# Combine weights as three bf16 parts, sorted rows in four loads, and four transfers at other times

## The edit

- The four combine weights of a row are carried as three bf16 parts (value, rest, rest of the rest; 12 numbers, so a sorted row is 1036 wide). GpSimd makes the parts before the scatter. They are transposed in bf16, and a matmul with a 12-row selector `sel12` adds them up as it broadcasts.
- The 512 sorted rows of a tile come in four loads of 128 rows with a semaphore each. In a layer's first tile the gate/up weights from the second expert on are issued after the fourth of these has landed.
- `p` and `w_ple` are loaded during the last expert tile, to buffers free by then; the gathered rows have 6 buffers in place of 8.
- The four parts of x are read back two branch chunks apart; the last weight conversion of a layer is issued in attention unit 6 rather than at the start of unit 7.

```diff
--- before.py
+++ after.py
...
         ident_b = sb("ident_b", [128, 128], BF16)
-        ones_b = sb("ones_b", [128, 128], BF16)
+        sel12 = sb("sel12", [12, 4], BF16)
         eps_t = sb("eps_t", [128, 1], F32)
...
         comb = TFa[:, 3, 256:512].rearrange("p (t c) -> p t c", c=16)
+        cw, cw_rest = RB[:, :, 0:4], RB[:, :, 4:8]
         OH = TB1f[:, 256:320].rearrange("p (t c) -> p t c", c=4)
...
         hrow_f = yTff[:, 0:NT * HC // 2].rearrange("p (t c) -> p t c", c=HC // 2)
-        hcomb = hrow_f[:, :, 512:516]
+        hcomb = hrow[:, :, 1024:1036].rearrange("p t (s c) -> p t s c", s=3)
         hTs = [yTf[:, 4096 * i:4096 * (i + 1)].rearrange("p (k s) -> p k s", k=8) for i in range(2)]
         ACT4 = [yTf[:, 8192 + 4096 * i:8192 + 4096 * (i + 1)].rearrange("p (c s) -> p c s", c=8) for i in range(2)]
-        hs = yTf[:, 16512:16512 + 4 * HC].rearrange("p (t c) -> p t c", c=HC)
-        hs_f = yTff[:, 8256:8256 + 2 * HC].rearrange("p (t c) -> p t c", c=HC // 2)
-        hs_comb = hs_f[:, :, 512:516]
-        combT = yTff[0:4, 10320:10832]
+        hs = yTf[:, 16576:16576 + 4 * HC].rearrange("p (t c) -> p t c", c=HC)
+        hs_f = yTff[:, 8288:8288 + 2 * HC].rearrange("p (t c) -> p t c", c=HC // 2)
+        hs_comb = hs[:, :, 1024:1036]
+        combT = yTf[0:12, 20720:21232]
         YS = [PRf[:, 0:1024], PRf[:, 1024:2048], yTff[:, 10832:11856]]
-        SQN = yTf[:, 16512:17536]
-        yg = [yTff[:, 1024 * i:1024 * (i + 1)] for i in range(8)]
+        SQN = yTf[:, 16576:17600]
+        yg = [yTff[:, 1024 * i:1024 * (i + 1)] for i in range(NY)]
         hTf = hT[:].rearrange("p k s -> p (k s)")
...
         WD = [R16[:, 2048 * i:2048 * (i + 1)].rearrange("p (f d) -> p f d", f=2) for i in range(4)]
-        PB = R16[:, 0:4096].rearrange("p (t c) -> p t c", t=NT)
+        PB = hTf[:, 12288:16384].rearrange("p (t c) -> p t c", t=NT)
         PT = R16[:, 4096:8192].rearrange("p (k s) -> p k s", k=2)
-        WP = PR[:].rearrange("p a c -> p (a c)")[:, 0:2048].rearrange("p (k d) -> p k d", k=2)
+        WP = yTf[:, 12288:14336].rearrange("p (k d) -> p k d", k=2)
 
...
                         pooling_load(e, li, 2)
-                    weights_convert(e, li, u)
+                    if u < 7:
+                        weights_convert(e, li, u)
                     if u in (3, 4):
...
                     decay_v_pool(e, li, u, 3)
+                if u == 6 and i == 20:
+                    weights_convert(e, li, 7)
                 for g in groups_done(u, i - 4):
...
             for i in range(4):
+                e.wait_ge(*gate_mm.at(li, 8 + 8 * i))
                 e.dma_start(out=x_sb[:, 4 * i:4 * i + 4, :], in_=src[:, 4 * i:4 * i + 4, :]).then_inc(*x_back[i].dma(li))
...
             e.wait_ge(*r_dve.at(li, "comb"))
-            e.tensor_reduce(hcomb, comb.rearrange("p t (g x) -> p t x g", g=4), AX.X, ALU.add).then_inc(*r_dve.up(li, "hcomb"))
+            e.tensor_reduce(cw, comb.rearrange("p t (g x) -> p t x g", g=4), AX.X, ALU.add).then_inc(*r_dve.up(li, "cw"))
 
...
 
+        def combine_parts_pool(e, li):
+            e.wait_ge(*r_dve.at(li, "cw"))
+            e.tensor_copy(hcomb[:, :, 0, :], cw).then_inc(*r_pool.up(li, 0))
+            e.wait_ge(*r_pool.at(li, 0))
+            e.tensor_tensor(cw_rest, cw, hcomb[:, :, 0, :], ALU.subtract).then_inc(*r_pool.up(li, 1))
+            e.wait_ge(*r_pool.at(li, 1))
+            e.tensor_copy(hcomb[:, :, 1, :], cw_rest).then_inc(*r_pool.up(li, 2))
+            e.wait_ge(*r_pool.at(li, 2))
+            e.tensor_tensor(hcomb[:, :, 2, :], cw_rest, hcomb[:, :, 1, :], ALU.subtract).then_inc(*r_pool.up(li, 3))
+
         def expert_pool(e, li):
...
                 e.wait_ge(*zero_store.at())
+            combine_parts_pool(e, li)
+            e.wait_ge(*r_pool.at(li, 3))
             e.wait_ge(*r_dve.at(li, "widx"))
...
                     n = 4 * j + e4
+                    if n == 1:
+                        e.wait_ge(*hs_load[3].at(li, 0))
                     if n >= 6:
...
 
+        def sorted_sp(e, li, j):
+            for tt in range(4):
+                e.dma_start(out=hs_f[:, tt, :], in_=h_s[512 * j + 128 * tt:512 * j + 128 * (tt + 1)]).then_inc(*hs_load[tt].dma(li, j))
+
         def expert_sp(e, li):
...
                 if j == 0:
-                    e.dma_start(out=hs_f, in_=h_s[0:512].rearrange("(t p) c -> p t c", p=128)).then_inc(*hs_load.dma(li, 0))
+                    sorted_sp(e, li, 0)
                 if j + 1 < NJ:
                     e.wait_ge(*ct_mm.at(li, j))
-                    e.dma_start(out=hs_f, in_=h_s[512 * (j + 1):512 * (j + 2)].rearrange("(t p) c -> p t c", p=128)).then_inc(*hs_load.dma(li, j + 1))
+                    sorted_sp(e, li, j + 1)
                 for tt in range(4):
...
         def sorted_pe(e, li, j):
-            e.wait_ge(*hs_load.at(li, j))
             if j >= 2:
...
             for tt in range(4):
+                e.wait_ge(*hs_load[tt].at(li, j))
                 if tt >= 2:
...
             for tt in range(4):
-                ins = e.transpose(pb[6][0:4, tt * 128:(tt + 1) * 128], hs_comb[:, tt, :], ident_f[:])
+                ins = e.transpose(pbb(6)[0:12, tt * 128:(tt + 1) * 128], hs_comb[:, tt, :], ident_b[:])
             ins.then_inc(*ct_mm.up(li, j))
...
             e.wait_ge(*ct_mm.at(li, j))
-            e.copy(combT, pb[6][0:4, :]).then_inc(*ct_act.up(li, j))
+            e.copy(combT, pbb(6)[0:12, 0:512]).then_inc(*ct_act.up(li, j))
 
...
                         e.wait_ge(*cb_act.at(li, n - 1))
-                    e.matmul(pb[7], ident_f[0:4, e4:e4 + 1].to_broadcast([4, 128]), combT, start=True, stop=True).then_inc(*cb_mm.up(li, n))
+                    e.matmul(pb[7], sel12[:, e4:e4 + 1].to_broadcast([12, 128]), combT, start=True, stop=True).then_inc(*cb_mm.up(li, n))
                     for fc in range(2):
...
         def combine_pool(e, li):
+            e.wait_ge(*eu_mm.at(li, 23, 1))
+            e.dma_start(out=PB, in_=p_d[li].rearrange("(t p) c -> p t c", p=128)).then_inc(*pe_in_load.dma(li))
+            e.wait_ge(*ed_mm.at(li, NJ - 2, 3, 1))
+            e.dma_start(out=WP, in_=wp_d[li].rearrange("(k p) d -> p k d", p=128)).then_inc(*wp_load.dma(li))
             e.wait_ge(*eu_mm.at(li, 25, 1))
...
                 e.wait_ge(*y_store[(4 * NJ - 1 - i) % 3].at(li, 4 * NJ - 1 - i))
-            e.dma_start(out=PB, in_=p_d[li].rearrange("(t p) c -> p t c", p=128)).then_inc(*pe_in_load.dma(li))
-            e.dma_start(out=WP, in_=wp_d[li].rearrange("(k p) d -> p k d", p=128)).then_inc(*wp_load.dma(li))
             for t in range(NT):
-                if t >= 8:
-                    norm_root(e, li, 2, t - 8)
-                    e.wait_ge(*x_moe.at(li, t - 8))
-                e.indirect_dma_start(out=yg[t % 8], out_offset=None, in_=y_s, in_offset=bass.IndirectOffsetOnAxis(ap=pos_u[:, t:t + 1], axis=0)).then_inc(*yg_load[t % 8].dma(li, t))
+                if t >= NY:
+                    norm_root(e, li, 2, t - NY)
+                    e.wait_ge(*x_moe.at(li, t - NY))
+                e.indirect_dma_start(out=yg[t % NY], out_offset=None, in_=y_s, in_offset=bass.IndirectOffsetOnAxis(ap=pos_u[:, t:t + 1], axis=0)).then_inc(*yg_load[t % NY].dma(li, t))
 
         def combine_dve(e, li, t):
-            e.wait_ge(*yg_load[t % 8].at(li, t))
-            e.tensor_tensor(x_sb[:, t, :], x_sb[:, t, :], yg[t % 8], ALU.add).then_inc(*x_moe.up(li, t))
+            e.wait_ge(*yg_load[t % NY].at(li, t))
+            e.tensor_tensor(x_sb[:, t, :], x_sb[:, t, :], yg[t % NY], ALU.add).then_inc(*x_moe.up(li, t))
 
...
                 e.tensor_scalar(ic16[:, g, :], ic16[:, g, :], float(2 ** (g + 1)), None, ALU.min).then_inc(*const_dve.up(g))
+            e.tensor_reduce(sel12[:], ident_f[0:12, 0:12].rearrange("p (s c) -> p c s", c=4), AX.X, ALU.max).then_inc(*const_dve.up("sel"))
             e.wait_ge(*const_dve.at(3))
...
```

More of the change, by code:

```diff
@@ L23 @@
 NJ = 7
-HC = 1032
+NY = 6
+HC = 1036
 O_POOL, O_DQ, O_DK, O_DV, O_FQ, O_FK, O_FV, O_FZ, O_GZ = 0, 512, 1024, 1536, 2048, 2560, 3072, 3584, 3592
@@ L250, in emit @@
         gu_load, wd_load = [sig("gu_load%d" % i) for i in range(6)], [sig("wd_load%d" % i) for i in range(4)]
-        conv, zero_store, h_scat, hs_load = sig("conv"), sig("zero_store"), sig("h_scat"), sig("hs_load")
-        y_store, yg_load = [sig("y_store%d" % i) for i in range(3)], [sig("yg_load%d" % i) for i in range(8)]
+        conv, zero_store, h_scat, hs_load = sig("conv"), sig("zero_store"), sig("h_scat"), [sig("hs_load%d" % i) for i in range(4)]
+        y_store, yg_load = [sig("y_store%d" % i) for i in range(3)], [sig("yg_load%d" % i) for i in range(NY)]
         pe_in_load, wp_load = sig("pe_in_load"), sig("wp_load")
@@ L265, in emit @@
         gate_mm, br_mm, gate_act, br_dve, out_mm, x_out = (sig(n) for n in ("gate_mm", "br_mm", "gate_act", "br_dve", "out_mm", "x_out"))
-        r_mm, r_dve, r_act, rank_mm = (sig(n) for n in ("r_mm", "r_dve", "r_act", "rank_mm"))
```

(4 more changed lines are left out.)

## The program it belongs to

```python
for l in range(2):
    h = rms_norm(x, attn_norm_g[l])
    # pooling mixer, differential attention, forgetting attention: three branches of width 512
    br = jnp.einsum('bsnc,ncd->bsnd', branches, w_branch[l])
    gates = jax.nn.sigmoid(gz.reshape(B, S, 3, D))          # gz: columns of h @ w_in
    x = x + jnp.sum(gates * br, axis=2) @ w_out[l]

    hf = rms_norm(x, ffn_norm_g[l]).reshape(B * S, D)
    x = x + hierarchical_moe(hf, ...)                       # below

    hp = rms_norm(x, ple_norm_g[l])
    x = x + jax.nn.sigmoid(hp @ w_ple_gate[l]) * (p[l] @ w_ple[l])    # p: 2048 x 256

def hierarchical_moe(h, ...):
    g_prob = softmax(h @ w_rg + b_rg); gp, gi = lax.top_k(g_prob, 1)  # one of 4 groups
    e_logit = (h @ w_re + b_re).reshape(T, 4, 4)                      # 4 experts in each
    ew, ei = lax.top_k(softmax(e_logit of group gi), 2)
    weight = gp * ew / jnp.sum(ew, axis=-1, keepdims=True)            # combine weights
    act = silu(h @ w_gate[e]) * (h @ w_up[e])                         # 1024 -> 256
    return sum over the two chosen e of (act * weight[e]) @ w_down[e] # 256 -> 1024
```

## Baseline

| what | us |
|---|---|
| median of three runs | 3316.17 (3210.26 to 3377.81) |
| the profiled execution's own time | 3204.66 |
| span in the profile, slowest core (core 3); all cores | 3203.1; 3176.4 to 3203.1 |
| busy PE / DVE / ACT / POOL | 2563.4 / 1542.8 / 1199.3 / 870.1 |
| issue of the first load of sorted rows to the first transpose (chain of waits, layer 0) | 18.77, from 1109.85 on |

### Its profile

One profiled execution on the slowest core, in us unless ns is written; L12 is line 12 of the kernel. 1 busy time (PEld: TensorE's weight loads), 2 busy tenths in 40 slices (PEclk: granted clock), 3 DMA queues, 4 the chain that ended last, 5 costly groups with the idle time before them and its releaser, 6 DMA issues.

```text
span 3203.1 us, 52243 instructions; the slowest of 8 cores (3176.4 to 3203.1 us)
## 1 busy us (share of the span) xinstructions
PE 2563.4 (80%) x17885; PEld 1321.5 (41%) x17885; DVE 1542.8 (48%) x2983; ACT 1199.3 (37%) x1673; POOL 870.1 (27%) x1002
## 2 busy tenths in 40 slices
PE   3688878868999289996767887887789991999957
PEld 2355544433444144442334554454334441444423
DVE  3566653563545323332855666445635471333346
ACT  4255556541113222222643555655411241222234
POOL 4334344421111311112423343543111123111131
PEclk7899999988999699997988999898899995999989
DMA  8744445436442455647344444563353416455562
GB/s 170 116 53 51 51 51 61 53 34 143 35 41 29 107 176 178 222 161 163 82 98 50 51 51 51 56 78 50 50 114 30 48 23 184 145 184 184 170 166 112
DMA packets 212686, 310.08 MB, mean 97 GB/s; under 512 B 150208, under 2 KB 158928, under 8 KB 203728
## 3 DMA queue, kind: packets, MB, share of 16 engines
q0 software_dynamic: 177088, 209.13, 39.2%
q1 hardware_dynamic: 35344, 97.61, 9.4%
HBM read 340.52 MB, written 112.32 MB: 141 GB/s over the span
## 4 chain that ended last, share of the span: by engine, by line
PE 61%; issue 15%; DVE 11%; ACT 6%; DMA 5%; POOL 2%; DVEq 0%; ACTq 0%; POOLq 0%; SPq 0%
PE PSa L1113 10%; PE PSa L646 7%; PE PSa L1368 6%; PE PSa L1390 6%; PE PSa L1373 6%; PE PSa L1118 5%; PE PSa L835 3%; PE PSa L1468 3%; DVE PR L600 2%; PE PSa L1363 2%; PE PSa L1129 2%; PE PSa L788 2%; PE PSa L842 2%; PE PSa L777 2%; DMA wsl<-w_branch 1%
## 5 line engine op out<-in xcount | busy, mean ns | idle before, releaser
L646 PE MATMUL PSa<-wsl,hT 128*128 128x384 bf16 x2048 | 429.7, 345 | 42.4 <-DVE x_sb L662 18.3
L1113 PE MATMUL PSa<-hT,wsl 128*128 128x512 bf16 x1536 | 370.3, 385 | 28.5 <-DMA wsl<-w_branch 26.7
L1145 ACT ACTIVATE TB<-PSa 128x512 bf16<-128x512 f32 x192 | 114.6, 597 | 465.1 <-PE PSa L1113 461.6
L811 ACT ACTIVATE x_sb<-PSa 128x1024 bf16<-128x1024 f32 x224 | 224.1, 1020 | 132.1 <-PE PSa L788 117.1
L1415 DVE TENSOR_TENSOR TFa<-TFa,PSa 128x512 f32<-128x512 f32 x112 | 77.0, 688 | 398.2 <-PE PSa L1373 269.4
L646 PEld LDWEIGHTS PSa<-wsl,hT 128*128 128x128 bf16 x2048 | 183.6, 102 | 196.8 <-issue 122.8
L804 ACT ACTIVATE x_sb<-PSa 128x1024 bf16<-128x1024 f32 x224 | 225.2, 1020 | 87.3 <-PE PSa L777 86.8
L835 PE MATMUL PSa<-x_sb 128*128 128x129 bf16 x2176 | 182.2, 229 | 83.8 <-ACT x_sb L804 44.5
L1113 PEld LDWEIGHTS PSa<-hT,wsl 128*128 128x128 bf16 x1536 | 151.6, 99 | 215.5 <-issue 39.2
L842 PE MATMUL PSa<-R,x_sb 128*128 128x65 bf16 x2176 | 128.7, 201 | 98.7 <-DVE x_sb L892 50.4
L835 PEld LDWEIGHTS PSa<-x_sb 128*128 128x128 bf16 x2176 | 146.8, 101 | 142.9 <-issue 124.4
(11 more groups left out here) (249 smaller groups left out, 4565.7 us busy)
## 6 DMA issues: line engine op xcount, KB each, us to landing
wgu_s<-moe_w_gu POOLq DMA_DIRECT2D x16, 2048.0 KB, 25.8
wsl<-w_in POOLq DMA_DIRECT2D x96, 256.0 KB, 5.1
y_s<-PR SPq DMA_DIRECT2D x38, 512.0 KB
x_sb<-x SPq DMA_DIRECT2D x8, 2048.0 KB, 24.3
wdn_s<-moe_w_dn POOLq DMA_DIRECT2D x16, 1024.0 KB, 33.3
yT<-h_s SPq DMA_DIRECT2D x14, 1032.0 KB
y_s<-yT SPq DMA_DIRECT2D x18, 512.0 KB
x_s<-x_sb SPq DMA_DIRECT2D x4, 2048.0 KB, 7.3
```

Source lines behind the costliest of these rows:

```text
L646: ins = e.matmul(bk[:, 0:384], hT[:, k, tsl(t)], wv[:, k, 0:384], start=(k == 0), stop=(k == 7))
L811: e.activation(P, PSa[:, b0:b0 + 2, :].rearrange("p b c -> p (b c)"), AF.Exp, scale=0.125).then_inc(*e_act.up(li, u, i))
L1113: ins = e.matmul(pb[bg], wv[:, k, :], hT[:, k, qsl(q)], start=(k == 0), stop=(k == 7))
```

## Forecast, written ahead of the run

Where the change acts, TensorE sets the pace or waits for a transfer; 45 + 4 + 26 + 22 + 20 = 117 us off 3204.66 gives about 3088, stated as 3095 us for higher timed runs, range 3050 to 3215.

## On the chip

The kernel now needs 3.3% less time.

| what | before | changed |
|---|---|---|
| median of four runs, us | 3266.76 (3210.26 to 3377.81) | 3111.74 (3095.74 to 3361.17) |
| the profiled execution's own time | 3204.66 | 3095.74 |
| spans of the eight cores in it | 3176.4 to 3203.1 | 3081.6 to 3094.2 |
| PE busy, granted clock of the slowest core | 2563.4, 0.919 | 2506.3, 0.932 |

The ratio is 0.9673, with a 95% interval of 0.9639 to 0.9707: the changed kernel is 3.3% faster, some 105 us. (The highest time on either side comes from an execution in which a die ran at a lower clock; the ratio leaves those out.)

A forecast was written before the change was run, and what follows sets the result against it.

The forecast's parts named there:

- the spread of the runs: Whole kernel: separately timed runs lay somewhat higher than the profiled one, so about 3088 us was stated as 3095.
- The broadcast: Expert tiles: f32 broadcast of combine weights holds TensorE 1.05 us, bf16 0.24 at most; 56 times, 45 us off.
- the transposes: Expert tiles: the four f32 transposes of each tile (0.60 us), at perhaps half, give some 4 us more.
- The first sorted rows: Each layer's first tile: landing falls from 18.8 us to 5 to 6 with one weight load beside it; 26 us off.
- The four GpSimd operations: Routing, ahead of the scatter: four Pool operations should hide behind the rank scan.
- p out of the gather's way: Ahead of the embedding: first gathered landing falls from 15.5 to about 6 us, issue 2.1 us earlier; 22 us, both layers.
- x in four parts: Branches: reading x back in four pieces takes about 20 us off the 26.7 us wait for branch weights.
- The way it could have failed: Expert tiles: weights cannot follow shorter tiles, 8 us waiting in each of 14 (112 us); with crowded conversions about 3215 us.
- the two weight conversions in one attention unit: Attention: two conversions crowded into one unit cost another 10 us, part of the not-faster case.

## Looking back

### Why the prediction was right, and which of its terms were not

The prediction was 3095 us with a range of 3050 to 3215, from a sum of 117 us off the profiled execution; measured were 3111.74 us as the median, a profiled execution of 3095.74 us, and a gain of 104.2 us in the stages (ratio 0.9673). That the profiled execution came within 1 us of the forecast is in part luck: two terms were too large, by 8 and by 9 us, two were too small, by 3 and by 2, the stages hold 5 us less than the whole lost, and 7 us had been added for the spread of the runs. The main cause of the gain is that TensorE sheds the f32 broadcast of the combine weights in the expert tiles, where little else holds it up: with the f32 weights put back alone, the seven tiles of the two layers took 348.9 and 349.7 us in place of 327.7 and 327.9, 43 of the some 105 us, and the whole kernel's ratio to the kernel before went from 0.9673 to 0.9794.

- **The broadcast, forecast 45 us and 4 us for the transposes.** Right in kind, somewhat too large: the tiles lost 20.5 and 20.2 us. The bf16 broadcast holds TensorE for 0.32 us, not for the 0.24 us that one of eight gate matmuls takes, so an expert gave 0.73 us (8.06 to 7.33) and 56 of them 41 us. That is all that the tiles lost, so the transposes, forecast at 4 us, gave next to nothing. The Trainium skill, FP8 and Floating Point Precision, section TensorE Precision Notes, says that a true f32 matmul makes four passes through the array; the trace has 1.05 us from the f32 broadcast's start to the next instruction, which is 3.3 times the 0.32 us of the bf16 one and 4.4 times the 0.24 us of one of eight gate matmuls, so the four lie between the two.
- **The first sorted rows, forecast 26 us.** Right in mechanism: the load had shared the engines with the first tile's weight loads. On the slowest core, the time from the issue of the load to the first transpose fell from 18.8 to 4.3 us in layer 0 (5 to 6 were forecast), and the stretch from the rank matmul to the first transpose shrank by 15.9 and 13.9 us, 29.8 us in all, so the term was a little small. Most of it is the order, a smaller part the split into four loads: from the issue of the load to the first broadcast the kernel before took 25.5 and 25.1 us and the changed one 10.5 and 10.8; with all weights issued at once it was 22.3 and 22.1, 23 us more in both layers, and with a single load of rows in the right order 13.5 and 13.3, 5.5 us more. The forecast had the order alone bring 5 to 6 us from the issue to the first transpose; with the order alone it was 6.9. The four GpSimd operations hide, as forecast: the first scatter comes 13.1 and 12.7 us after the rank matmul with them and without.
- **p out of the gather's way, forecast 22 us.** Right: 12.8 and 11.0 us. (The forecast's own figures, 15.5 us down to 6 and an issue 2.1 us earlier, twice, add up to 23.) With p and w_ple put late again alone, the gap grew by 11.7 and 10.4 us, and the first gathered rows were used 13.6 us after their issue in place of 5.0. The Trainium skill, DMA: Bandwidth & Descriptors, section Two DMAs through the same engine are not ordered, says that descriptors within one queue of an engine start in order; these times agree with it.
- **x in four parts, forecast 20 us.** This is the term that missed: 6.8 and 4.2 us, 11.0 together. It took the collision to be with the 8 MB as a whole. In fact each part of 2 MB was issued 0.8 to 1.3 us behind the load of the next chunk's weights, and four waits of 1.05 to 3.42 us stayed in each layer on the slowest core (14.0 us together). The first of each layer cost clock besides: eight matmuls took 3.57 and 3.55 us behind it in place of 1.89. With each part issued half a chunk later, the waits were gone and the branches gave another 8.4 and 9.1 us, so parts rightly placed are worth 28.5 us, of which the change took 11.0. The other half of the step, the earlier conversion, did nothing for the branches: with x read at once and the conversion still early, the wait was 25.4 us against 26.7, and the branches took 344.3 and 342.2 us against 343.7 and 342.3.
- **The way it could have failed** was that expert weights could not follow shorter tiles. It did not come: the list of TensorE's waits holds none for them, at a DMA share of 0.64 (0.56 before). Nor did the two weight conversions in one attention unit cost the 10 us that were feared: the attention stages are the same within 2 us. The six gather buffers in place of eight cost nothing either: the embedding's 122.8 and 100.4 us are those of before (122.9 and 99.9).

What stays open: the conversion moved to attention unit 6 was not tried alone, and with a single load of rows two cores took another 4 to 5 us ahead of the first broadcast for a reason that the trace does not show. The attention stages differ by up to 9 us from kernel to kernel where nothing in them was changed, so that effects under some 10 us are shown by the stages and not by the whole. That holds for the half chunk too: its 17.5 us in the branches do not show in its ratio of 0.9700 (0.9672 to 0.9728).

### What to carry to other kernels

Where one engine's stream is dense, count the small odd instructions in it: a broadcast of 1.05 us, 56 times, was worth more than any one wait here (41 us, against 29 for the first rows). Where a wait is for a transfer, look first at what else was issued in the same microseconds: holding all weight loads but one back behind 1 MB of rows gave 23 us and splitting the rows some 5, and four reads of 2 MB moved by half a chunk gave 17 us more in their stage. Read the effect of each part from its own stage on all cores, since the whole time hides 10 us easily, and begin the stretch at the instruction that the change touches: one that also held the landing of the scatter showed 1.6 us where 5.5 were at work.

### What the runs showed of the hardware

- A short wait can cost more than itself. TensorE of the slowest core waited 3.42 us in the branches and then, at a granted clock of 0.50 (its level of 1.2 GHz), took 3.57 us for eight matmuls that take 1.89 us otherwise; it waited 2.07 us in layer 1 and took 3.55 us; after waits of 1.05, 1.34, 1.67 and 1.91 us it took 1.89 us. These two lines of the changed kernel's layer 1 lie next to each other in length of wait and differ in what follows:

```profile
2289.28 3.55 PE L1119 MATMUL PSa<-hT,wsl 128*128 128x512 bf16 x8 [2.07 <-DMA wsl<-w_branch]
...
2358.03 1.89 PE L1119 MATMUL PSa<-hT,wsl 128*128 128x512 bf16 x8 [1.91 <-DMA wsl<-w_branch]
```

The length of the wait alone does not decide it. In the same kernel, core 0 was at full pace behind a wait of 2.98 us, and core 3 was not behind one of 1.96 us:

```profile
786.31 1.89 PE L1119 MATMUL PSa<-hT,wsl 128*128 128x512 bf16 x8 [2.98 <-DMA wsl<-w_branch]
```

```profile
2299.01 3.48 PE L1119 MATMUL PSa<-hT,wsl 128*128 128x512 bf16 x8 [1.96 <-DMA wsl<-w_branch]
```

- How saturated a window is can be seen at once in the stretches: before the change, the landing of the first sorted rows had a DMA share of 0.99 and 315 GB/s; after it, the landing of the first quarter of them had 0.53 and 174 GB/s. The rows come sooner while less is moved. First the kernel before, then the changed one:

```profile
1110.00:1128.70 18.70, 0.00 (x0) 0.00 (x0) 0.00 (x0) 0.00 (x0) 2.57 (x3) 0.50 0.99 315
```

```profile
1098.70:1103.00 4.30, 0.01 (x1) 0.04 (x2) 0.00 (x0) 0.00 (x0) 0.00 (x0) 0.50 0.53 174
```

- Two transfers on different queues hold each other up. x goes through SyncE's queue and the weights through GpSimd's, and the weights were still late. The Trainium skill, DMA: Bandwidth & Descriptors, section Queues, rings and completion order, says that each DMA engine takes turns between its queues packet by packet; the waits that came with issues 0.8 to 1.3 us apart, and went with issues 4 to 6 us apart, agree with it.
